# Final normalisation inside the last expert job, and the down bias added by VectorE

## The edit

The last job is taken out of the loops and gets code of its own; it is always 112 wide. While it runs, `sum_rows` without its rows is loaded into weight buffers 0 and 1 and normalised: tiles 0 to 3 (times g and plus b) by GpSimd, the rest mainly by VectorE. The job's own up to 112 rows are gathered from `sum_rows`, completed with bias and down result on VectorE, normalised apart, and written by an indirect DMA over the output after all eight tile stores. In all other jobs the bias matmuls are gone: SyncE loads the expert's bias row replicated over the partitions (0.5 MB, and 0.13 MB for the tail layout), VectorE adds it to the PSUM result into `y_rows`, and ScalarE then scales `y_rows` in place. In the last job GpSimd makes three of the four low parts of the down weights.

```diff
             def load_b_row(row):
+                sp.dma_start(b_row[:, :], row.to_broadcast((P, D))).then_inc(s_b_row, 16)
+                for q in range(QUARTERS):
+                    sp.dma_start(b_tail[q * TAIL:(q + 1) * TAIL, :],
+                                 row[:, q * QW:(q + 1) * QW].to_broadcast((TAIL, QW))).then_inc(s_b_row, 16)
...
+                sp.wait_ge(s_biased, biased(j - 1, 2))
+                load_b_row(b_dn[bass.ds(e, 1), :])
             for s in s_sum:
-                sp.wait_ge(s, added(jobs))
+                sp.wait_ge(s, added(final))
-            sp.wait_ge(s_tile, jobs * GU)
-            sp.wait_ge(s_down, down_n(jobs - 1, DN))
             for i in range(NT):
+                if i % 4 == 0:
+                    sp.wait_ge(s_tile, unit_n(final, i // 4 * 2 + 1))
                 sp.dma_start(fin[:, i], sum_rows[i * P:(i + 1) * P, :]).then_inc(s_fin[i], 16)
             for i in range(NT):
-                sp.wait_ge(s_x1, NT + i + 1)
+                sp.wait_ge(s_end_tile[i], 1)
                 sp.dma_start(out[i * P:(i + 1) * P, :], fin[:, i]).then_inc(s_out, 16)
...
-                if k0 == 0:
-                    pe.matmul(tb[h], select[:, :], bias_rows[:, h * 512:(h + 1) * 512], start=True, stop=False)
...
-                for c in range(QUARTERS):
-                    pe.matmul(tail_bank[c * TAIL:(c + 1) * TAIL, 0:QW], select[:, 0:TAIL].bitcast(F32),
-                              bias_rows[:, c * QW:(c + 1) * QW].bitcast(F32), start=True, stop=False)
...
+            for u in range(GU):
+                gate_up(final, u, FINAL)
+            for n in range(DN):
+                down(final, n, FINAL, True)
...
 ScalarE
+            units(final, FINAL)
+            root(1, slice(0, EARLY))
+            split_down(final, DN - 1)
+            ac.wait_ge(s_nrm, NT + 1)
+            for i in range(EARLY):
+                centre(fin[:, i], i)
+            root(2, slice(EARLY, NT))
+            ac.wait_ge(s_nrm, NT + 2)
+            for i in range(EARLY, NT):
+                centre(fin[:, i], i)
+            root(3, slice(NT, NT + 1))
+            ac.wait_ge(s_nrm, NT + 3)
+            centre(end_rows, NT)
...
 VectorE
+            def add_bias(j, part):
+                ve.wait_ge(s_down, down_n(j, 2 + part))
+                if part == 0:
+                    ve.wait_ge(s_b_row, (j + 1) * 16 * (QUARTERS + 1))
+                    for s in s_sum:
+                        ve.wait_ge(s, added(j))
+                if part < 2:
+                    cols = slice(part * 512, part * 512 + 512)
+                    last = ve.tensor_tensor(y_rows[:, 0, cols], tb[part], b_row[:, cols], ALU.add)
+                else:
+                    ve.wait_ge(s_xcol, j * 3 + 4)
+                    last = ve.tensor_tensor(y_rows[0:QP, 1, 0:QW], tail_bank[0:QP, 0:QW], b_tail[0:QP, :], ALU.add)
+                last.then_inc(s_biased, 1)
...
+            def last_rows(half):
+                ve.wait_ge(s_down, down_n(final, 2 + half))
+                cols = slice(half * 512, half * 512 + 512)
+                ve.scalar_tensor_tensor(end_rows[:, cols], tb[half], gate_next[:, 0:1], end_rows[:, cols],
+                                        ALU.mult, ALU.add).then_inc(s_end_y, 1)
+                ve.wait_ge(s_end_y, half + 1)
+                return mark(ve.bn_stats(end_stats[:, NT, 6 * half:6 * half + 6], end_rows[:, cols]))
+            for u in range(GU):
+                out_of_psum(final, u, FINAL)
+                if u > 0:
+                    act_rest(final, u - 1)
+                times_sigmoid(final, u, FINAL)
+                if u >= GU - EARLY:
+                    seen = tile_stats(u - (GU - EARLY))
+            act_rest(final, GU - 1)
+            variance(0, EARLY, seen)
+            tile_stats(EARLY)
+            down_rest_n = DN - 1
+            ve.wait_ge(s_hi, final * DN + DN)
...
+            scales(1, 0, EARLY)
+            for i in range(EARLY + 1, NT):
+                seen = tile_stats(i)
+            variance(EARLY, NT, seen)
+            ve.wait_ge(s_end_gather, 16)
+            ve.scalar_tensor_tensor(end_rows, b_row[:, :], gate_next[:, 0:1], end_rows, ALU.mult, ALU.add)\
+              .then_inc(s_end_sums, 1)
+            scales(2, EARLY, NT)
+            last_rows(0)
+            times_g(EARLY)
+            seen = last_rows(1)
+            variance(NT, NT + 1, seen)
+            times_g(EARLY + 1)
+            scales(3, NT, NT + 1)
+            plus_b(EARLY + 1)
+            times_g(EARLY + 2)
+            plus_b(EARLY + 2)
+            times_g(EARLY + 3)
+            plus_b(EARLY + 3)
+            ve.tensor_tensor(end_rows, end_rows, gb2[:, 0], ALU.mult).then_inc(s_end_g, 1)
+            ve.wait_ge(s_end_g, 1)
+            ve.tensor_tensor(end_rows, end_rows, gb2[:, 1], ALU.add).then_inc(s_end_rows, 1)
...
 GpSimd
+            down_rest(0)
+            po.indirect_dma_start(out=end_rows, out_offset=None, in_=sum_rows[:, :],
+                                  in_offset=bass.IndirectOffsetOnAxis(ap=idx_next[0:P, 0:1], axis=0))\
+              .then_inc(s_end_gather, 16)
+            down_rest(1)
+            down_rest(2)
             po.wait_ge(s_gb2, 32)
-            for i in range(NT):
-                po.wait_ge(s_gx, NT + i + 1)
-                po.tensor_tensor(fin[:, i], fin[:, i], gb2[:, 1], ALU.add).then_inc(s_x1, 1)
+            for i in range(EARLY):
+                po.wait_ge(s_xn, NT + i + 1)
+                po.tensor_tensor(fin[:, i], fin[:, i], gb2[:, 0], ALU.mult).then_inc(s_end_pool, 1)
+                po.wait_ge(s_end_pool, i + 1)
+                po.tensor_tensor(fin[:, i], fin[:, i], gb2[:, 1], ALU.add).then_inc(s_end_tile[i], 1)
+            po.wait_ge(s_gx, NT + 1)
+            po.tensor_tensor(fin[:, EARLY], fin[:, EARLY], gb2[:, 1], ALU.add).then_inc(s_end_tile[EARLY], 1)
+            po.wait_ge(s_end_rows, 1)
+            po.wait_ge(s_out, 16 * NT)
+            po.indirect_dma_start(out=out[:, :],
+                                  out_offset=bass.IndirectOffsetOnAxis(ap=idx_next[0:P, 0:1], axis=0),
+                                  in_=end_rows, in_offset=None, bounds_check=SEQ - 1, oob_is_err=False)\
+              .then_inc(s_end_scatter, 16)
```

More of the change, by code:

```diff
@@ L52 @@
 LOOPS = len(WIDTHS)
-JOBS = EXPERTS + OVER + LOOPS - 1
+JOBS = EXPERTS + OVER + LOOPS
+FINAL = WIDTHS[-1]
+EARLY = 4
 LISTS = MORE + LOOPS
@@ L122, in build_program @@
         act = sb("act", [P, KD, SLOTS])
-        bias_rows = sb("bias_rows", [P, D], F32R)
-        select = sb("select", [P, P], F32R)
+        b_row = sb("b_row", [P, D])
+        b_tail = sb("b_tail", [P, QW])
         inner = sb("inner", [P, 2, 2, SLOTS])
@@ L175, in build_program @@
         scale_b = place("scale_b", [P, D], F32, 56 * kb)
-        fin = place("fin", [P, NT, D], F32, 0)
+        fin = nc.alloc_sbuf_tensor_at("fin", [P, NT, D], F32, offset=raw_at)
+        end_stats = nc.alloc_sbuf_tensor_at("end_stats", [P, NT + 1, 12], F32, offset=onehot_at)
+        end_norm = nc.alloc_sbuf_tensor_at("end_norm", [P, 6, NT + 1], F32, offset=onehot_at + 512)
+        end_rows = x_rows[:, 0]
         gb2 = gb1
@@ L261, in build_program @@
         s_gb2, s_out = sem("s_gb2"), sem("s_out")
+        s_end_lo = sem("s_end_lo")
+        s_end_gather, s_end_scatter = sem("s_end_gather"), sem("s_end_scatter")
+        s_end_sums, s_end_y, s_end_g, s_end_rows = (sem("s_end_sums"), sem("s_end_y"), sem("s_end_g"),
+                                                    sem("s_end_rows"))
+        s_end_pool = sem("s_end_pool")
+        s_end_tile = [sem(f"s_end_tile{i}") for i in range(NT)]
         block = ctx.enter_context(nc.Block())
@@ L285, in down_n, with biased @@
             return j * DN_STEPS + DN_STEPS + step + 1
+        def biased(j, part):
+            return j * 3 + 3 + part + 1
         def added(j):
@@ L374, in _ @@
             sp.wait_ge(s_tab, 2)
-            jobs = sp.value_load(table[0:1, 0, TABLE - 1:TABLE], min_val=EXPERTS, max_val=JOBS)
+            final = sp.value_load(table[0:1, 0, TABLE - 1:TABLE], min_val=EXPERTS - 1, max_val=JOBS - 1)
             load_weights(0, 5)
-            with sp.Fori(1, jobs) as j:
+            load_b_row(b_dn[0:1, :])
+            with sp.Fori(0, final) as before:
+                j = before + 1
                 e = sp.value_load(table[0:1, 0, bass.ds(j, 1)], min_val=0, max_val=EXPERTS - 1)
@@ L593, in _ @@
             pe.wait_ge(s_tab, 2)
-            pe.wait_ge(s_b_rows, 3)
             turn_x(0)
-            jobs = pe.value_load(table[0:1, 0, TABLE - 1:TABLE], min_val=EXPERTS, max_val=JOBS)
+            final = pe.value_load(table[0:1, 0, TABLE - 1:TABLE], min_val=EXPERTS - 1, max_val=JOBS - 1)
             starts = [0] + [pe.value_load(table[0:1, 0, T_ENDS + n:T_ENDS + n + 1], min_val=n + 1, max_val=JOBS)
@@ L613, in run_job @@
                     down_tail(j)
-            for width, start, end in zip(WIDTHS, starts, starts[1:] + [jobs]):
```

(144 more changed lines are left out.)

106 lines of the change are left out of this document (36 added, 70 removed).

## The computation

```python
x = layer_norm(ALPHA * x + pool_mixer(x), mix_ln_g, mix_ln_b)
gates = softmax(top4(x @ router_w + router_b))
def expert_ffn(xb, w_gu, b_gu, w_dn, b_dn):
    h = xb @ w_gu + b_gu
    g = minimum(h[..., 0::2], 7.0)
    up = clip(h[..., 1::2], -7.0, 7.0)
    return ((up + 1.0) * g * sigmoid(1.702 * g)) @ w_dn + b_dn
h = sum over the four experts of gate * expert_ffn(x)
out = layer_norm(ALPHA * x + h, ffn_ln_g, ffn_ln_b)
```

## Baseline

| | |
|---|---|
| median of 3 runs | 1600.62 us (1600.42 to 1603.06) |
| profiled execution | 1601.83 us, span 1600.0 us, granted clock 0.97 |
| PE / DVE / ACT / POOL busy | 94% / 52% / 37% / 23% of the span |
| chain that ended last | PE 91%, DVE 3%, DMA 2%, ACT 1%, POOL 1% |
| bias matmuls, 512 columns (L560) | 64 |
| bias matmuls, 256 columns (L575) | 160 (8 in each of 20 jobs with a tail) |
| HBM traffic | 439.53 MB read, 35.52 MB written, 297 GB/s |
| gate/up of the last job ends, its down ends | 1537.7 us, 1550.3 us |

### Profiler output for the unedited kernel

The page is one execution under the profiler, slowest core; times in us unless marked ns, Lnnn a source line. Parts: engine busy times, 40 slices in busy tenths (PEclk is TensorE's granted clock), DMA queues, the critical chain, the costliest instruction groups (busy, mean ns, idle before and its releaser), DMA issues.

```text
span 1600.0 us, 45889 instructions
## 1 busy us (share of the span) xinstructions
PE 1506.5 (94%) x18250; PEld 1378.2 (86%) x18250; DVE 830.0 (52%) x1687; ACT 586.1 (37%) x1044; POOL 368.4 (23%) x588
## 2 busy tenths in 40 slices
PE   6939999999999999999999999999999999999970
PEld 6829988999888999888999988889999999999960
DVE  3755433554444554444555444455555555556646
ACT  2522333323333333333433333343344444444432
POOL 1242101123121122112122211212222222322224
PEclk9959999999999999999999999999999999999995
DMA  8876766987788987888998888889999999999935
GB/s 288 273 285 214 261 231 250 331 304 265 263 279 286 343 299 273 281 275 296 316 332 290 285 286 284 306 306 346 337 335 351 352 349 349 362 366 366 363 106 210
DMA packets 233261, 475.78 MB, mean 297 GB/s; under 512 B 15104, under 2 KB 20592, under 8 KB 233088
## 3 DMA queue, kind: packets, MB, share of 16 engines
q1 hardware_dynamic: 217184, 431.18, 74.8%
q0 software_dynamic: 16032, 43.92, 10.9%
HBM read 439.53 MB, written 35.52 MB: 297 GB/s over the span
## 4 chain that ended last, share of the span: by engine, by line
PE 91%; DVE 3%; DMA 2%; ACT 1%; POOL 1%; issue 1%; SPq 0%; POOLq 0%; DVEq 0%; ACTq 0%
PE pair L547 57%; PE pair L564 7%; PE pair L566 7%; PE pair L565 7%; PE pair L579 4%; PE pair L533 2%; PE pair L446 1%; PE pair L560 1%; DMA raw<-w_dn 1%; PE pair L519 1%; PE pair L421 1%; DVE fin L980 1%; PE pair L575 1%; ACT fin L635 1%; DMA x_t<-x 1%
## 5 line engine op out<-in xcount | busy, mean ns | idle before, releaser
L547 PE MATMUL pair<-x_cols,raw 128*64 128x132 f32 (+7 forms) x13824 | 937.3, 274 | 3.5 <-issue 3.5
L547 PEld LDWEIGHTS pair<-x_cols,raw 128*64 128x64 f32 (+1 forms) x13824 | 923.0, 149 | 16.5 <-issue 16.0
L946 DVE TENSOR_SCALAR inner<-pair,bias_cur 128x160 f32<-128x160 f32 x256 | 97.5, 381 | 530.9 <-PE pair L547 528.8
L932 DVE TENSOR_TENSOR w_parts<-raw,w_parts 128x2048 fp32r<-128x2048 f32 x128 | 292.6, 2286 | 78.6 <-ACT w_parts L723 78.6
L711 ACT ACTIVATE sig<-inner 128x160 f32<-128x160 f32 x256 | 85.4, 334 | 579.9 <-DVE inner L946 579.6
L723 ACT ACTIVATE w_parts<-raw 128x2048 fp32r<-128x2048 f32 x128 | 244.1, 1907 | 124.6 <-DMA raw<-w_dn 96.5
L564 PE MATMUL pair<-w_parts,act_parts 128*128 128x512 f32 x512 | 202.9, 396 | 0.2 <-DVE w_parts L932 0.2
L566 PE MATMUL pair<-w_parts,act_parts 128*128 128x512 f32 x512 | 200.2, 391 | 0.0
L565 PE MATMUL pair<-w_parts,act_parts 128*128 128x512 f32 x512 | 199.6, 390 | 0.0
L1103 POOL CAST select<-kc 128x128 fp32r x32 | 9.3, 289 | 652.5 <-PE pair L579 480.6
L1077 POOL DMA_INDIRECT sum_rows<-y_rows,idx_cur x66 | 107.8, 1633 | 71.2 <-ACT y_rows L690 37.9
(11 more groups left out here) (141 smaller groups left out, 917.4 us busy)
## 6 DMA issues: line engine op xcount, KB each, us to landing
raw<-w_gu SPq DMA_DIRECT2D x256, 1024.0 KB, 11.1
raw<-w_dn SPq DMA_DIRECT2D x128, 1024.0 KB, 11.4
x_t<-x SPq DMA_DIRECT2D x8, 512.0 KB, 8.5
x_rows<-x_t SPq DMA_DIRECT2D x8, 512.0 KB, 6.0
sum_rows<-y_rows SPq DMA_DIRECT2D x8, 512.0 KB, 3.3
fin<-sum_rows SPq DMA_DIRECT2D x8, 512.0 KB, 6.5
out<-fin SPq DMA_DIRECT2D x8, 512.0 KB, 2.7
gb<-ln SPq DMA_DIRECT2D x4, 512.0 KB, 11.4
```

Source lines behind the costliest of these rows:

```text
L547: last = pe.matmul(ub[r][c:c + group, t * SLOTS:t * SLOTS + width], w[:, k, t, c:c + group], x_cols[:, k, 0:width], start=t == 0 and k == ...
L932: ve.tensor_tensor(w_parts[:, 1, n % PARTS], raw[:, GU // 2 + h, k0:k0 + 4], w_parts[:, 0, n % PARTS].bitcast(F32), ALU.subtract).then_inc ...
L946: ve.tensor_scalar(g, gate, bias(u), LIMIT, ALU.add, ALU.min).then_inc(s_in, 1)
```

## Timing with the edit

New time over old: 0.9912, so faster.

| | before | after |
|---|---|---|
| median | 1600.68 us | 1587.67 us (four runs, 1585.18 to 1588.18) |
| ratio after / before | | 0.9912, 95% interval 0.9895 to 0.993 |
| span of the profiled execution | 1600.0 us | 1583.4 us |

The kernel is faster by 13 us, or 0.9%, which is beyond the interval, where 36.6 us were forecast; 1587.67 us lies outside the stated range.

A forecast was written before the change was run, and what follows sets the result against it. The prediction took TensorE to bound the jobs and a chain of DVE, ScalarE and GpSimd the last 50 us; 1600.6 - 26 (bias matmuls) - 18 (end) + 7 (DMA loss) = 1564 us, range 1550 to 1580.

The forecast's parts named there:

- the new end: After the last gate/up: 62 us to the end of the span were to become 44 us, a gain of about 18 us.
- Bias matmuls: On TensorE: 20 jobs losing eight small matmuls (0.57 us) and 32 losing two wide ones (0.46 us) gain 26 us.
- DMA: In the narrow jobs: 0.64 MB more bias rows per job cost 1.7 us; the last six give back 7 us.
- what the buffers would hide: In the narrow jobs: the buffers were to hide some 7 us of the cost of loading bias rows.
- The bias part as a whole: In the jobs: the bias matmul gain less the loss from row loads, 26 - 7 = 19 us.
- The stall behind the square root: In the last job: the fourth w_dn split comes behind the square root, so TensorE stalls about 2 us.
- GpSimd as the limit of the end: After gate/up: scales about 12 us, nine GpSimd passes 21, store 3, scatter 8, so GpSimd limits the end at 44 us.
- The rival: In all 12 narrow jobs: replicated rows make weights 4 us late each, 48 us, giving 1605 us; chance of slower 0.03.

## Afterwards

### Why the prediction was partly right and the time wrong

**Main cause.** The change gained 13 us: about 11 us by the bias part (1590.48 us with the old end) and the rest, some 2 to 3 us and within the noise, by the new end. The new end was forecast to gain 18 us and is where the prediction fell. Its cause is VectorE, which ends the program, and not GpSimd or TensorE. In the last job TensorE needed 50.1 us, as it waited 9.4 us for VectorE, where it needed 38.0 before the change; so most of the 13.5 us by which the tail behind it became shorter were spent in the job. Three things made VectorE late, and a fourth loss lies ahead of the last job:

- GpSimd arithmetic blocks it. Each of three subtractions of 4.5 us held a VectorE instruction of 0.28 to 0.29 us for 4.4 us. With these subtractions given back to VectorE, at 2.3 us each, the kernel took 1581.63 us, 6 us less. Behind the last low part, 13.4 us more were lost in the same way; giving the nine GpSimd products and sums to VectorE too added 11.0 us of work to it and left 1579.24 us.
- It has its own work. The statistics of four tiles, 5 us of VectorE, stand in the gate/up units. With them moved behind the units, and the subtractions by VectorE, the last job fell from 44.1 to 40.0 us on TensorE, but the time stayed (1584.5 us, against 1581.63): the work only moved.
- It started late. ScalarE waited 7.1 us for the first down weights of the last job, and VectorE 6.3 us for ScalarE. Without the bias rows ScalarE's wait was still 5.5 us; what the rest of it costs was not measured apart.
- The bias rows delay the weights. Without these rows (only the first job's are loaded) the kernel took 1577.29 us, 10.4 us less, 9.0 of them ahead of the last job in the profiled executions.

Without the subtractions on GpSimd and without the rows the kernel took 1571.66 us.

**Bias matmuls, forecast 26 us.** Right in kind, 12% too large. Intervals between jobs fell by 0.89 us where there is a tail and by 0.46 us where there is none: 20 x 0.89 + 12 x 0.46 = 23.3 us. The wide ones were sized exactly. The eight small matmuls were taken at 0.57 us, their duration in the chain that ended last, where their removal frees 0.43 us: a group's duration in the chain is no measure of what its removal frees.

**DMA, forecast 7 us back.** Right in kind and place, 3 us too small. TensorE was 22.05 us ahead at dispatch 27 and 15.2 us at the start of the last job. Summed as the shortfall against 0.46 us per job, the intervals give 9.7 us, and taking the row loads away gave 10.4 us. The three narrowest intervals went to 39.5 to 39.8 us, where 38.0 less 0.46 was wanted: 2 us each for 0.64 MB, where 368 GB/s give 1.7 us. The mis-sized term is what the buffers would hide: it was put at 7 us without a row behind it, and the forecast's own numbers do not meet, as 12 jobs at 1.7 us less 7 us are 13 us and not 7.

**The bias part as a whole** was forecast at 26 - 7 = 19 us and measured, alone on the old end, at 11.4 us: besides the two terms above, the old end became 1.1 us longer, with the addition on VectorE now in it.

**The stall behind the square root, forecast 2 us.** Wrong step. ScalarE did split the fourth weights only after the root, but TensorE had not yet come that far: it waited 3.8 and 5.6 us, the second time until 1539.11 us, for the low parts of the activations, which VectorE had not yet made. The split held up VectorE instead, by 0.9 us:

```profile
1539.65 1.89 ACT L743 ACTIVATE w_parts<-raw 128x2048 fp32r<-128x2048 f32 x1
...
1541.57 2.29 DVE L1086 TENSOR_TENSOR w_parts<-raw,w_parts 128x2048 fp32r<-128x2048 f32 x1 [0.88 <-ACT w_parts L743]
```

The step assumed VectorE free between gate/up units; in the last job it was busy or blocked for 35.7 of 50.1 us and, from 1516 us on, nearly without a gap.

**GpSimd as the limit of the end, forecast 12 + 21 + 3 + 8 = 44 us from the end of gate/up.** Wrong step, and the largest: it took 61.1 us (1522.3 to 1583.4). GpSimd began its nine instructions at 1545.6, 23 us behind gate/up and not 12, and took 26 us, as they ran at up to 3.3 us against VectorE. VectorE's last sum of a full tile ended later still, at 1575.0, 3.5 us behind GpSimd's last; then 3.0 us of store and 5.4 to the end of the scatter and of the program, less than the 11 us forecast. The forecast priced GpSimd's instructions by their length in the kernel before and gave VectorE's work behind the first scales no price. With no GpSimd arithmetic left in the end (1579.24 us) the stretch from gate/up to the end still took 52.6 us, with VectorE busy from 1537.6 to 1571.0 us, so blocking is not the whole of the miss: the 8.6 us left above the forecast come with VectorE's own work and its late start, whose shares no run separates. The timeline of before held a warning. Its first product of VectorE stood alone and took 1.23 us; the seven others began beside a GpSimd sum of the tile before and took 1.77 to 1.88 us:

```profile
1569.46 2.35 POOL L1113 TENSOR_TENSOR fin<-fin,gb 128x1024 f32<-128x1024 f32 x1 [13.60 <-DVE fin L980]
1571.05 1.85 DVE L980 TENSOR_TENSOR fin<-fin,gb 128x1024 f32<-128x1024 f32 x1
...
1590.53 2.35 POOL L1113 TENSOR_TENSOR fin<-fin,gb 128x1024 f32<-128x1024 f32 x1 [1.16 <-DVE fin L980]
1592.08 1.88 DVE L980 TENSOR_TENSOR fin<-fin,gb 128x1024 f32<-128x1024 f32 x1 [1.31 <-ACT fin L635]
```

The Trainium skill, page "SBUF — State Buffer", section "Who interferes with whom", states the rule: a VectorE instruction with two SBUF inputs contends with a GpSimd instruction that reads SBUF, and the one that issues second blocks fully. The trace agrees, with 0.29 us against 4.47, the end 0.15 us behind GpSimd's. The same section says that an instruction with at most one SBUF input outside the two-port modes does not contend, and the trace agrees there also: a sum of a PSUM tile and an SBUF tile took 0.74 us beside GpSimd and beside none, and statistics took 0.69 us. One SBUF input alone did not spare an instruction, though: a `tensor_scalar` over 128x4 was held (2.22 us against 0.17), and the same over 128x1 was not (0.15 us beside a GpSimd sum). Whether the first ran in a two-port mode no run shows.

**The rival** (each row load costs far more than its bytes, 4 us in each of the 12 narrow jobs): it did not come. The last five intervals paid 1.0 to 2.3 us each, the narrow ones ahead of them 0.5 us in all. (The pieces in small packets are 0.13 of the 0.64 MB, a fifth of the bytes and not a quarter.)

### What to carry to other kernels

Before handing work to GpSimd to relieve VectorE, list the VectorE instructions with two SBUF inputs that will run beside it, and the `tensor_scalar` ones from SBUF to SBUF: each may last as long as the GpSimd instruction, even if it has four elements, so twenty microseconds on GpSimd can cost VectorE what it spares, and more where a matmul waits for the short one. Work "hidden" in a stage is hidden only if the engine that feeds the critical one has room there; add that engine's busy time unit by unit. Where transfers already fill the queue, replacing a matmul by a load can lose: here 0.46 us were gained and 2 us paid in each of the last jobs.

### What the runs showed of the hardware

- A VectorE `tensor_scalar` over 128x4, 0.17 us alone, lasted 2.22 us beside a GpSimd product, and a `scalar_tensor_tensor` over 128x1 2.10 us instead of 0.16: in these cases the neighbour's length set the time, not the instruction's own.
- The blocking goes both ways. GpSimd's product of 128x1024 took 2.35 us first in line and 3.2 to 3.3 us when VectorE held it up.
- With weights streaming, the rate was 364 GB/s from 1130 to 1250 us and 368 GB/s from 1460 to 1500, with a DMA share of 1.05 to 1.06. Before, the last of these windows had 368 GB/s at 1.05 already, and the added bytes did not raise it, although TensorE had not waited for a weight: a full queue without a wait is a warning for any change that adds bytes.
- After idle stretches of 3.8 and 5.6 us in the last job, the granted clock was 0.66 from 1526 to 1530 us and 0.50 from 1538 to 1542 (1.2 GHz for part or all of them), and matmuls of 512 columns stepped by 0.43 us and not 0.23. About 19 of them did: an estimate from these steps is some 4 us on TensorE, inside the 12.1 us by which the last job became longer.
